# Decay and in-context-rate products of the RWKV steps as three fp32r products of high and low parts

## The chip, the cores and the metric

The kernel runs on one core of a Trainium2 chip, in one launch. The metric is the device time of one execution in microseconds (us); less is better. Runs are compared by their median.

## The reference, cut to what matters

One RWKV-7 layer is followed by one dilated attention layer; both end in a gated MLP. The change touches the RWKV layer, where the decay and the in-context rate come out of small (rank 64) products:

```
xs = p + (prev - p) * mu                      # p: (T, ...) columns of the input projection
r, k, v, wd, ad, gd = split(xs, ...)
w_log = -softplus(-(w0 + tanh(wd) @ w2)) - 0.5    # w2: (64, 768)
decay = exp(-exp(w_log))
a = sigmoid(a0 + ad @ a2)                     # a2: (64, 768)
g = sigmoid(gd) @ g2                          # g2: (128, 768)
# 12 heads of 64, T = 512 tokens: S = S * w_t + sa (kk_t a_t)^T + v_t k_t^T ; y_t = S r_t
```

All tensors are f32.

## The kernel before

Features lie on the 128 partitions and the 512 tokens along the free dimension. The 12 heads are worked on in six pairs, 128 features each. `step(j, front, back, post, fill)` is written out per engine: in step j the *front* of pair j (projections of k, r, v, decay, rate, normalised keys, Gram products) runs beside the *back* of pair j-1 (inverse of the triangular system, state chain) and the *post* of pair j-2 (normalisation and gate). Steps 0 to 5 have a front, steps 1 to 6 a back. Each engine runs its own list in program order; semaphores, counted up, order the engines against each other.

**The products.** `lora` holds, on partitions 0 to 63, tanh(wd), and on 64 to 127, ad; `ws` holds the two matching weight blocks of the pair, 128x128. `lora_products(j, back)` multiplies the upper half into one PSUM bank (decay) and the lower into another (rate), each with 64 contraction rows, 128 output rows and 512 columns. Both are fp32 products of the raw values. The products of pair 0 are made at the start of step 0; those of pair j+1 at the end of step j, after the last Gram evictions (`gr_ev`), and followed in steps 1 to 4 by the last output product `outputs_state(j, 7)` and then by the quarters of the next projection. ScalarE reads the two banks first thing in the next step (`w_sig`, `a_sig`).

**Parts.** In `split_product` and `quarter`, for the big projections, a product of f32 values is made as three fp32r products: high x high, high x low, low x high. The high part is a copy rounded to fp32r (`copy`, L1327, on ScalarE; L2522 on GpSimd) and the low part the difference (`lower`, L1910, on VectorE; L2524 on GpSimd). The gate's product (`wg`, `sig_g`) and the bonus (`rrk`) already work on such parts, whose arrays (`sig_hi`, `sig_lo`, `wg_hi`, `wg_lo`, `rrk_hi`, `rrk_lo`) lie beside the arena of raw values. Semaphores `part_hi` and `part_lo` count high and low parts as they are made.

**The tail of a step.** On ScalarE: the own part of v (L1489), in step 0 the copies of `sig_hi` and `blk_r`, the `rrk_hi` copy, then the two copies of PQ out of PSUM (L1597), which `state_terms` on TensorE waits for, then the state updates (L1485). On VectorE: the shifted part of v (L1977), in step 0 `sig_lo`, then `rrk_lo`, then in steps with a back the additions into MT (L2156) and Rp (L2161), and the Gram evictions (L2170), two for each half of the Gram products. TensorE makes the first Gram half, turns two tiles to tokens, and begins the second half only after the first two evictions.

**Loads.** The DMA queue of SyncE loads `ws` for pair j+1 (L505) once the products of pair j are made and after the wait for the gate product of step j (L514, L515).

Of the kernel before, what the change touches and what calls it, by code (L numbers as in the profile page):

```python
# [32 lines left out]
F32R = mybir.dt.float32r  # L33
# [4 lines left out]
P = 128  # L38
HP = P // 2
T = 512  # L40
# [5 lines left out]
PAIRS = 6  # L46
# [87 lines left out]
def trunk(nc, xT, memT, consts, params, ropes, masks, w_small, w_mem, w_pairs, w_ring, outT):  # L134
    ctx = ExitStack()
    with ctx:
# [5 lines left out]
        def sem(name):  # L142
            if name not in made:
                made[name] = ctx.enter_context(nc.semaphore(name))
            return made[name]


        def tensor(group, name, shape, dt=F32):
            return group.enter_context(nc.sbuf_tensor(name, shape, dt))
# [20 lines left out]
        with ExitStack() as rwkv_layer:  # L170
            h_lo = tensor(rwkv_layer, "h_lo", [P, KD, T], F32R)
            h_hi = tensor(rwkv_layer, "h_hi", [P, KD, T], F32R)
            q_hi = tensor(rwkv_layer, "q_hi", [P, OSLOTS, QW], F32R)
            q_lo = tensor(rwkv_layer, "q_lo", [P, OSLOTS, QW], F32R)
            arena = tensor(rwkv_layer, "arena", [P, ARENA])
            sig_hi = tensor(rwkv_layer, "sig_hi", [P, T], F32R)[:, :]
            sig_lo = tensor(rwkv_layer, "sig_lo", [P, T], F32R)[:, :]
            wg_hi = tensor(rwkv_layer, "wg_hi", [P, P], F32R)[:, :]
            wg_lo = tensor(rwkv_layer, "wg_lo", [P, P], F32R)[:, :]
            rrk_hi = tensor(rwkv_layer, "rrk_hi", [P, T], F32R)[:, :]  # L180
            rrk_lo = tensor(rwkv_layer, "rrk_lo", [P, T], F32R)[:, :]
            blk_r = tensor(rwkv_layer, "blk_r", [P, P], F32R)[:, :]
# [81 lines left out]
        def part(*shape):  # L264
            n = int(np.prod(shape))
            a = arena[:, at[0]:at[0] + n]
            at[0] += n
            assert at[0] <= ARENA, at[0]
            if len(shape) == 2:
                a = a.rearrange("p (a b) -> p a b", b=shape[1])  # L270
            if len(shape) == 3:
                a = a.rearrange("p (a b c) -> p a b c", b=shape[1], c=shape[2])
            if len(shape) == 4:
                a = a.rearrange("p (a b c d) -> p a b c d", b=shape[1], c=shape[2], d=shape[3])
            return a


        lora, sig_g = part(T), part(T)
        ws, wg = part(P), part(P)
# [56 lines left out]
        bank = [psum[:, i, :] for i in range(8)]  # L336
# [61 lines left out]

        def krv_bank(t, back):
            return (2, 3, 6 if back else 2)[t]  # L400

        def decay_bank(back):
            return 3 if back else 0
# [14 lines left out]
        def tokens(c, p):  # L418
            return slice(2 * c * CHUNK + p * CHUNK, 2 * c * CHUNK + (p + 1) * CHUNK)

        def head(hh):

            return slice(HD * hh, HD * hh + HD)
# [151 lines left out]
        def _(pe):  # L575
            def mm(out, lhsT, rhs, first=True, last=True):
                return nc.tensor.matmul(out, lhsT, rhs, start=first, stop=last, skip_group_check=True)  # L577
# [147 lines left out]
            def two(c):  # L725
                return [(p, hh) for p in range(2) for hh in range(2)]
# [163 lines left out]

            def lora_products(j, back):

                pe.wait_ge(sem("ws_in"), 16 * j + 16)
                for i in range(2):
                    mm(bank[(decay_bank, lora_bank)[i](back)][:, :], ws[head(i), :], lora[head(i), :]).then_inc(sem("lora_mm"), 1)

            def step(j, front, back, post, fill):

# [10 lines left out]
                for v in range(LEVELS):  # L909
                    if back:  # L910
                        inverse_y(j, v, post)
                    fill(2 + 2 * v)
                    if back:
                        inverse_d(j, v)
                    if v == 2 and front:
                        pe.wait_ge(sem("kk_sq"), j + 1)
                        pe.wait_ge(sem("a_sig"), j + 1)
                        if back:
                            pe.wait_ge(sem("w1_sb"), j)
                        else:  # L920
                            pe.wait_ge(sem("ma_y"), 2)
                        for c in range(CP):
                            for p, hh in two(c):
                                q = mm(bank[hh][head(p), c:c + 1], sc1[head(hh), tokens(c, p)], ones[head(hh), 0:1])
                        q.then_inc(sem("kkss_mm"), 1)
                    fill(3 + 2 * v)
                    if v == 1 and post:
                        y_to_features(j)
                    if v == 2 and back:
                        pe.wait_ge(sem("part_lo"), 2 * j + 1)  # L930
                        if post:
                            pe.wait_ge(sem("y_ln"), j - 1)
                        mm(bank[6][:, :], wg_hi, sig_hi, True, False)
                        mm(bank[6][:, :], wg_hi, sig_lo, False, False)
                        mm(bank[6][:, :], wg_lo, sig_hi, False, True).then_inc(sem("g_mm"), 1)
                        pe.wait_ge(sem("w1_sb"), j)
                        mm(bank[7][:, :], blk_r, rrk_hi, True, False)
                        mm(bank[7][:, :], blk_r, rrk_lo, False, True).then_inc(sem("bonus_mm"), 1)
# [383 lines left out]
        def _(act):  # L1322
# [3 lines left out]
            def copy(out, in_):  # L1326
                return nc.scalar.activation(out, in_, ACT.Copy)  # L1327
# [160 lines left out]
            def own_part(dst, b, j, k, sig):  # L1488
                nc.scalar.activation(dst, bank[b][:, :], ACT.Identity, scale=dcol(j, k)).then_inc(sem(sig), 1)  # L1489

            def step(j, front, back, post):
# [90 lines left out]
                if front:  # L1582
                    act.wait_ge(sem("krv_mm"), 3 * j + 3)
                    if back:
                        act.wait_ge(sem("bonus"), j)
                    own_part(vx, krv_bank(2, back), j, MUV, "own")
                    if not back:
                        mem_output(0, 3)
                        copy(sig_hi, sig_g).then_inc(sem("part_hi"), 1)
                        copy(blk_r, blk)  # L1590
                    act.wait_ge(sem("rk"), j + 1)
                    copy(rrk_hi, rrk).then_inc(sem("part_hi"), 1)
                if back:
                    for i in range(2):
                        act.wait_ge(sem("pq_mm"), 2 * j + (i - 1))
                        first = 4 - 4 * i
                        copy(PQ[:, :, 2 * i:2 * i + 2, :, :].rearrange("p h c a d -> p h (c a d)"), psum[:, first:first + 2, 0:2 * P])\  # L1597
                            .then_inc(sem("pq_sb"), 1)
                    state(j, 1)
                    state(j, 2)  # L1600
# [293 lines left out]
        def _(dve):  # L1894
# [13 lines left out]
            def lower(dst, src, high, sig):  # L1908

                V.tensor_tensor(dst, src, high.bitcast(F32), ALU.subtract).then_inc(sem(sig), 1)  # L1910
# [139 lines left out]
            def step(j, front, back, post):  # L2050
# [54 lines left out]
                    V.tensor_tensor(y[:, bass.ds(j - 2, 1), :], yln.unsqueeze(1), gate.unsqueeze(1), ALU.mult)\  # L2105
                        .then_inc(sem("y_out"), 1)
                if back:
                    dve.wait_ge(sem("part_hi"), 2 * j + 1)
                    lower(wg_lo, wg, wg_hi, "part_lo")
                    inverse_add(j, 2)  # L2110
                if front:
# [34 lines left out]
                if front:  # L2146
                    dve.wait_ge(sem("own"), 3 * j + 5)
                    shifted(vx, bank[krv_bank(2, back)], pcol(j, MUV), "shifted")
                    if not back:
                        dve.wait_ge(sem("part_hi"), 1)  # L2150
                        lower(sig_lo, sig_g, sig_hi, "part_lo")
                    dve.wait_ge(sem("part_hi"), 2 * j + 2)
                    lower(rrk_lo, rrk, rrk_hi, "part_lo")
                if back:
                    dve.wait_ge(sem("rp_mm"), j)
                    V.tensor_tensor(MT.rearrange("p (c w) d -> p w c d", w=2),  # L2156
                                    psum[:, 0:2, :].rearrange("p w (c a d) -> p w c a d", a=2, d=HD)[:, :, :, 0, :],
                                    ident64.unsqueeze(1).unsqueeze(1).to_broadcast([P, 2, CP, HD]), ALU.add).then_inc(sem("mt_sb"), 1)
                    dve.wait_ge(sem("r_in"), j)
                    rp = Rp.rearrange("p (c w) t -> p w c t", w=2)  # L2160
                    V.tensor_tensor(rp, psum[:, 0:2, :].rearrange("p w (c a t) -> p w c a t", a=2, t=CHUNK)[:, :, :, 1, :], rp, ALU.add)\  # L2161
                        .then_inc(sem("rp_sb"), 1)
# [619 lines left out]
```

## Time and profile before

| | |
|---|---|
| median of 3 runs | 1329.87 us (1327.86 to 1330.13) |
| profiled execution, its own time | 1330.66 us |
| its span | 1328.90 us |
| mean granted TensorE clock | 0.998 |
| TensorE busy | 97% of the span |
| VectorE, ScalarE, GpSimd busy | 60%, 45%, 28% |
| steps 0 to 6 | about 72 to 335 us of the span |

Busy time is the union of an engine's instructions; matmuls overlap one another, so a matmul of 0.39 us may be followed by the next start after 0.23 us. The time from one start to the next is what an instruction costs its engine.

### The profile page before, as it was taken

Reading aid. Unit: us, or ns where it says so; the run is one execution under the profiler, and the core shown is the slowest. Engines: PE = TensorE matmul, PEld = TensorE weight load, DVE = VectorE, ACT = ScalarE, POOL = GpSimd, SP = SyncE. Lnnn points to the kernel's source line nnn. Section 1 sums busy time; section 2 is a strip of 40 time slices with the busy share of each in tenths; the row PEclk is TensorE's granted clock in tenths of the full one; section 3 lists DMA queues with packets and bytes.
Section 4 is the critical chain, followed back from the end, with each engine's and each line's share of the span. In section 5 each row is a group of like instructions: output and inputs, shape, how many; then the busy total and the mean of one; then the engine's idle time right before and its main releaser. Section 6 shows DMA issues by size and latency. Waiting matters only on the chain.

```text
span 1328.9 us, 25887 instructions
## 1 busy us (share of the span) xinstructions
PE 1288.9 (97%) x10448; PEld 1025.5 (77%) x10448; DVE 798.9 (60%) x1130; ACT 596.2 (45%) x952; POOL 375.6 (28%) x342
## 2 busy tenths in 40 slices
PE   6998999998999999999999999999999999999999
PEld 5876777776478888888888888776778888888887
DVE  4876667765467665346664448648576662366642
ACT  6575645563244443124444445547554441244421
POOL 4469767784420110001111146330211100011100
PEclk9999999999999999999999999999999999999999
DMA  8110111104023333233332242211123332233331
GB/s 321 48 35 18 54 54 39 54 22 174 20 80 95 97 104 127 69 92 96 96 125 82 91 142 81 64 49 33 33 96 95 96 130 91 80 95 95 119 111 39
DMA packets 30045, 114.22 MB, mean 86 GB/s; under 512 B 3456, under 2 KB 5248, under 8 KB 29184
## 3 DMA queue, kind: packets, MB, share of 16 engines
q1 hardware_dynamic: 29952, 112.89, 26.0%
q8 instruction: 70, 1.15, 0.4%
q14 instruction: 23, 0.19, 0.0%
HBM read 110.78 MB, written 2.10 MB: 85 GB/s over the span
## 4 chain that ended last, share of the span: by engine, by line
PE 84%; DVE 6%; ACT 3%; issue 2%; POOL 1%; DVEq 0%; POOLq 0%; ACTq 0%
PE bank L577 83%; PE bank L1247 1%; DVE head_stat L2300 1%; POOL w_lo L2647 1%; DVE arena L1924 1%; ACT arena L1444 0%; DVE sin_part L2290 0%; DVE cos_part L2317 0%; POOL roped L2639 0%; DVE in_lo L1935 0%; DVE cos_part L2286 0%; ACT w_hi L1327 0%; PE bank L1131 0%; ACT arena L1327 0%; PE bank L1154 0%
## 5 line engine op out<-in xcount | busy, mean ns | idle before, releaser
L1327 ACT ACTIVATE w_hi<-ring 128x1024 fp32r<-128x1024 f32 (+1 forms) x144 | 162.3, 1127 | 261.8 <-PE bank L577 261.8
L577 PE MATMUL bank<-in_hi,w_hi 128*128 128x512 f32 x704 | 274.9, 390 | 0.9 <-DVE in_lo L1935 0.9
L577 PE MATMUL bank<-in_hi,w_lo 128*128 128x512 f32 x704 | 273.9, 389 | 0.0
L577 PE MATMUL bank<-in_lo,w_hi 128*128 128x512 f32 x704 | 273.9, 389 | 0.0
L1910 DVE TENSOR_TENSOR w_lo<-ring,w_hi 128x1024 fp32r<-128x1024 f32 (+1 forms) x124 | 165.2, 1332 | 64.9 <-ACT w_hi L1327 64.6
L2622 POOL TENSOR_TENSOR z_raw<-silu,conv 128x512 f32<-128x512 f32 x40 | 51.5, 1288 | 538.5 <-DVE conv L2241 503.4
L577 PEld LDWEIGHTS bank<-in_hi,w_hi 128*128 128x128 f32 x704 | 132.1, 188 | 29.5 <-DVE in_lo L1935 1.3
L577 PEld LDWEIGHTS bank<-arena 64*64 64x64 f32 (+2 forms) x4064 | 111.0, 137 | 56.1 <-issue 41.9
L577 PEld LDWEIGHTS bank<-in_lo,w_hi 128*128 128x128 f32 x704 | 132.1, 188 | 27.8 <-issue 0.5
L577 PEld LDWEIGHTS bank<-in_hi,w_lo 128*128 128x128 f32 x704 | 132.1, 188 | 27.6
L577 PE MATMUL bank<-arena 64*64 64x64 f32 (+4 forms) x4064 | 134.5, 240 | 14.1 <-issue 6.8
L2241 DVE SCALAR_TENSOR_TENSOR conv<-up_raw,par,conv 128x511 f32<-128x511 f32 (+1 forms) x176 | 131.8, 749 | 18.1 <-DVE conv L2241 9.8
L577 PE MATMUL bank<-z_hi,w_hi 128*128 128x512 f32 x352 | 137.5, 391 | 0.1
L577 PE MATMUL bank<-z_lo,w_hi 128*128 128x512 f32 x352 | 137.1, 389 | 0.0
L577 PE MATMUL bank<-z_hi,w_lo 128*128 128x512 f32 x352 | 136.9, 389 | 0.0
L2198 DVE TENSOR_TENSOR x<-bank,x 128x512 f32<-128x512 f32 x48 | 33.1, 690 | 111.5 <-PE bank L577 111.5
L1910 DVE TENSOR_TENSOR z_lo<-z_raw,z_hi 128x512 f32 (+1 forms) x44 | 30.5, 692 | 97.8 <-ACT z_hi L1327 97.8
L1691 ACT ACTIVATE conv<-up_raw,par 128x512 f32<-128x512 f32 x88 | 71.2, 809 | 40.1 <-DVE up_raw L2233 39.7
L1327 ACT ACTIVATE z_hi<-z_raw 128x512 f32 (+1 forms) x44 | 27.8, 632 | 134.0 <-POOL z_raw L2622 123.2
L1327 ACT ACTIVATE arena<-bank 128x512 f32<-128x512 f32 (+1 forms) x84 | 47.8, 586 | 72.8 <-PE bank L577 61.5
L577 PEld LDWEIGHTS bank<-z_hi,w_hi 128*128 128x128 f32 x352 | 66.1, 188 | 15.5 <-DVE z_lo L1910 1.8
L577 PEld LDWEIGHTS bank<-z_hi,w_lo 128*128 128x128 f32 x352 | 66.1, 188 | 13.8
(276 smaller groups left out, 2171.1 us busy)
## 6 DMA issues: line engine op xcount, KB each, us to landing
ring<-w_ring SPq DMA_DIRECT2D x119, 512.0 KB, 3.5
ring<-w_ring SPq DMA_DIRECT2D x32, 704.0 KB, 4.1
ring<-w_pairs SPq DMA_DIRECT2D x18, 512.0 KB, 3.6
arena<-w_mem SPq DMA_DIRECT2D x2, 2048.0 KB, 19.7
arena<-w_ring SPq DMA_DIRECT2D x4, 512.0 KB, 5.0
x<-xT SPq DMA_DIRECT2D x1, 2048.0 KB, 10.3
outT<-x SPq DMA_DIRECT2D x8, 256.0 KB, 2.0
mask<-masks SPq DMA_DIRECT2D x1, 1536.0 KB, 6.8
```

The source lines that it names most:

```text
L577: return nc.tensor.matmul(out, lhsT, rhs, start=first, stop=last, skip_group_check=True)
L1247: m = nc.tensor.transpose(psum[:, 4:7, :].rearrange("p b t -> p (b t)")[:, at:at + P], sm[n % 3][:, b, q * P:(q + 1) * P], ident)
L1327: return nc.scalar.activation(out, in_, ACT.Copy)
L1691: nc.scalar.activation(conv[:, 2 * b + s, :], up_raw[:, 2 * b + s, :], ACT.Identity, scale=tap(l, tile, 2), bias=tap(l, tile, 3)).then_inc ...
L1910: V.tensor_tensor(dst, src, high.bitcast(F32), ALU.subtract).then_inc(sem(sig), 1)
L1924: V.reciprocal(rs, rs).then_inc(sem("hn_rc"), 1)
L2198: V.tensor_tensor(x[:, m, :], bank[out_bank(e, m)][:, :], x[:, m, :], ALU.add).then_inc(sem("x_up"), 1)
L2241: V.scalar_tensor_tensor(out=c[:, lag:T], in0=u[:, 0:T - lag], scalar=tap(l, 2 * p + (2 * HALF * half + s), 2 - lag), in1=c[:, lag:T], op0 ...
L2300: V.tensor_reduce(head_stat[:, g % 2, r, 0:h1], per_head(square_of(r)[:, 0:h1 * HD]), AX.X, ALU.add)\
L2622: G.tensor_tensor(z_raw[:, b, :], silu[:, b, :], conv[:, 2 * b + 1, :], ALU.mult).then_inc(sem("z_raw"), 1)
L2647: G.tensor_tensor(w_lo[:, n % 2, 0:w], ring[:, n % SLOTS, 0:w], w_hi[:, n % 2, 0:w].bitcast(F32), ALU.subtract).then_inc(sem("w_lo"), 1)
```

## The change

Products of pairs 1 to 5 are made from parts: six fp32r products on 64 rows in place of two fp32 ones, the two halves in turn. The product of pair 0 stays as it is. `lora_hi` and `lora_lo` are made once, in the tail of step 0, `ws_hi` and `ws_lo` in the tail of each of the steps 0 to 4 for the pair that follows. The low parts now lie in the same memory as the raw values that they are made from (the arena begins where they begin), those of `sig` and `wg` too; the room that this frees holds `lora_hi` and `ws_hi`. The counts of `part_hi` and `part_lo` are renumbered: three per step, with `gate_parts`, `bonus_parts` and `rank_parts`.

```diff
+            with ExitStack() as lows:
+                lora_lo = tensor(lows, "lora_lo", [P, T], F32R)[:, :]
+                sig_lo = tensor(lows, "sig_lo", [P, T], F32R)[:, :]
+                ws_lo = tensor(lows, "ws_lo", [P, P], F32R)[:, :]
+                wg_lo = tensor(lows, "wg_lo", [P, P], F32R)[:, :]
             arena = tensor(rwkv_layer, "arena", [P, ARENA])
+            lora_hi = tensor(rwkv_layer, "lora_hi", [P, T], F32R)[:, :]
             sig_hi = tensor(rwkv_layer, "sig_hi", [P, T], F32R)[:, :]
-            sig_lo = tensor(rwkv_layer, "sig_lo", [P, T], F32R)[:, :]
+            ws_hi = tensor(rwkv_layer, "ws_hi", [P, P], F32R)[:, :]
             wg_hi = tensor(rwkv_layer, "wg_hi", [P, P], F32R)[:, :]
-            wg_lo = tensor(rwkv_layer, "wg_lo", [P, P], F32R)[:, :]
...
+        def gate_parts(j):
+            return 3 * j + (2 if j <= PAIRS - 1 else 1)
+        def bonus_parts(j):
+            return 3 * j + 3
+        def rank_parts(j):
+            return 3 * j + 4
...
             def lora_products(j, back):
-                pe.wait_ge(sem("ws_in"), 16 * j + 16)
+                out = [bank[b(back)][:, :] for b in (decay_bank, lora_bank)]
+                if j == 0:
+                    pe.wait_ge(sem("ws_in"), 16)
+                    for i in range(2):
+                        mm(out[i], ws[head(i), :], lora[head(i), :]).then_inc(sem("lora_mm"), 1)
+                    return
+                pe.wait_ge(sem("part_lo"), rank_parts(j - 1))
                 for i in range(2):
-                    mm(bank[(decay_bank, lora_bank)[i](back)][:, :], ws[head(i), :], lora[head(i), :]).then_inc(sem("lora_mm"), 1)
+                    mm(out[i], ws_hi[head(i), :], lora_hi[head(i), :], True, False)
+                for i in range(2):
+                    mm(out[i], ws_hi[head(i), :], lora_lo[head(i), :], False, False)
+                for i in range(2):
+                    mm(out[i], ws_lo[head(i), :], lora_hi[head(i), :], False, True).then_inc(sem("lora_mm"), 1)
...
# ScalarE, tail of the step
                     if not back:
                         mem_output(0, 3)
                         copy(sig_hi, sig_g).then_inc(sem("part_hi"), 1)
+                        copy(lora_hi, lora).then_inc(sem("part_hi"), 1)
                         copy(blk_r, blk)
                     act.wait_ge(sem("rk"), j + 1)
                     copy(rrk_hi, rrk).then_inc(sem("part_hi"), 1)
+                    if j < PAIRS - 1:
+                        act.wait_ge(sem("ws_in"), 16 * j + 32)
+                        act.wait_ge(sem("lora_mm"), 2 * j + 2)
+                        copy(ws_hi, ws).then_inc(sem("part_hi"), 1)
...
# VectorE, tail of the step
                     if not back:
-                        dve.wait_ge(sem("part_hi"), 1)
+                        dve.wait_ge(sem("part_hi"), 2)
                         lower(sig_lo, sig_g, sig_hi, "part_lo")
-                    dve.wait_ge(sem("part_hi"), 2 * j + 2)
+                        dve.wait_ge(sem("lora_mm"), 2)
+                        lower(lora_lo, lora, lora_hi, "part_lo")
+                    dve.wait_ge(sem("part_hi"), bonus_parts(j))
                     lower(rrk_lo, rrk, rrk_hi, "part_lo")
+                    if j < PAIRS - 1:
+                        dve.wait_ge(sem("part_hi"), rank_parts(j))
+                        lower(ws_lo, ws, ws_hi, "part_lo")
```

The gate's product and `wg_lo` wait for `gate_parts(j)` in place of `2 * j + 1`.

## Rows read from the trace of the kernel before

**Rows 1.** The page, part 1: busy us, share of the span, instructions of each engine.
```profile
PE 1288.9 (97%) x10448; PEld 1025.5 (77%) x10448; DVE 798.9 (60%) x1130; ACT 596.2 (45%) x952; POOL 375.6 (28%) x342
```
**Rows 2.** Windows, steps 2 to 4: us; PE, PEld, DVE, ACT, POOL busy; PEclk; DMA.
```profile
153.50:194.90 41.40, 39.49 (x927) 30.51 (x925) 28.95 (x51) 23.28 (x46) 30.07 (x35) 1.00 0.14 45
194.90:237.60 42.70, 40.66 (x927) 31.72 (x925) 29.48 (x51) 23.43 (x46) 30.94 (x35) 0.96 0.13 43
237.60:278.20 40.60, 39.10 (x927) 30.33 (x925) 29.87 (x51) 23.25 (x46) 31.23 (x35) 1.00 0.13 45
```
**Rows 3.** Timeline, end of step 0: start, duration, instruction [idle before it <- releaser].
```profile
112.79 1.13 PE L577 MATMUL bank<-arena 64*128 64x512 f32 x4 [0.48 <-DVE arena L2170]
...
113.85 0.50 PE L577 MATMUL bank<-h_hi,last_slot 128*128 128x512 f32 x1
...
114.19 0.39 PE L577 MATMUL bank<-h_lo,last_slot 128*128 128x512 f32 x1
114.19 0.19 PEld L577 LDWEIGHTS bank<-h_hi,end 128*128 128x128 f32 x1
114.42 0.40 PE L577 MATMUL bank<-h_hi,end 128*128 128x512 f32 x1
```
**Rows 4.** Timeline, tail of step 2, ScalarE.
```profile
182.79 0.62 ACT L1327 ACTIVATE rrk_hi<-arena 128x512 fp32r<-128x512 f32 x1
183.31 1.07 ACT L1327 ACTIVATE arena<-bank 128x512 f32<-128x512 f32 x2
```
**Rows 5.** Timeline, tail of step 2, TensorE.
```profile
184.59 3.16 PE L577 MATMUL bank<-arena 64*64 64x64 f32 x156 [0.52 <-issue]
```
**Rows 6.** Timeline, step 6, TensorE, the same place.
```profile
322.31 0.69 PE L577 MATMUL bank<-arena 64*64 64x64 f32 x32 [0.20 <-issue]
```
**Rows 7.** Timeline, tail of step 0, ScalarE.
```profile
106.29 0.64 ACT L1327 ACTIVATE sig_hi<-arena 128x512 fp32r<-128x512 f32 x1
106.81 0.32 ACT L1327 ACTIVATE blk_r<-cst 128x128 fp32r<-128x128 f32 x1
107.01 0.64 ACT L1327 ACTIVATE rrk_hi<-arena 128x512 fp32r<-128x512 f32 x1
```
**Rows 8.** Timeline, step 2, SyncE's DMA queue.
```profile
173.45 0.33 SPq L505 DMA_DIRECT2D arena<-w_small  x1
```
**Rows 9.** DMA issues by line: KB each, median us to landing.
```profile
arena<-w_small SPq DMA_DIRECT2D x12, 64.0 KB, 1.8
```
**Rows 10.** Timeline, tail of step 2, VectorE.
```profile
183.59 0.81 DVE L1910 TENSOR_TENSOR rrk_lo<-arena,rrk_hi 128x512 fp32r<-128x512 f32 x1
186.58 0.69 DVE L2156 TENSOR_TENSOR arena<-bank,cst 128x512 f32<-128x512 f32 x1 [2.18 <-PE bank L577]
```
**Rows 11.** Timeline, the wg_lo subtraction in steps 1, 2 and 6.
```profile
127.22 1.38 DVE L1910 TENSOR_TENSOR wg_lo<-arena,wg_hi 128x128 fp32r<-128x128 f32 x1
...
170.59 0.83 DVE L1910 TENSOR_TENSOR wg_lo<-arena,wg_hi 128x128 fp32r<-128x128 f32 x1
...
335.02 0.28 DVE L1910 TENSOR_TENSOR wg_lo<-arena,wg_hi 128x128 fp32r<-128x128 f32 x1
```
**Rows 12.** Timeline, tail of step 0, VectorE.
```profile
106.96 1.04 DVE L1910 TENSOR_TENSOR sig_lo<-arena,sig_hi 128x512 fp32r<-128x512 f32 x1
107.92 1.10 DVE L1910 TENSOR_TENSOR rrk_lo<-arena,rrk_hi 128x512 fp32r<-128x512 f32 x1
108.94 1.28 DVE L2170 TENSOR_TENSOR arena<-bank,arena 128x512 f32<-128x512 f32 x2
```
**Rows 13.** Timeline, tail of step 0, TensorE, both Gram halves.
```profile
107.01 1.10 PE L577 MATMUL bank<-arena 64*64 64x128 f32 x32 [1.66 <-DVE arena L1977]
...
110.27 1.10 PE L577 MATMUL bank<-arena 64*64 64x128 f32 x32 [1.23 <-DVE arena L2170]
```
**Rows 14.** Windows, end of step 3; columns as in rows 2.
```profile
228.00:232.00 4.00, 2.79 (x137) 2.29 (x126) 2.44 (x4) 0.85 (x3) 2.46 (x4) 1.00 0.02 4
232.00:236.00 4.00, 3.69 (x102) 3.69 (x106) 1.26 (x2) 1.68 (x6) 0.00 (x0) 0.57 0.02 4
```

More of the change, by code:

```diff
@@ L929, in step @@
                     if v == 2 and back:
-                        pe.wait_ge(sem("part_lo"), 2 * j + 1)
+                        pe.wait_ge(sem("part_lo"), gate_parts(j))
                         if post:
@@ L2107, in step @@
                 if back:
-                    dve.wait_ge(sem("part_hi"), 2 * j + 1)
+                    dve.wait_ge(sem("part_hi"), gate_parts(j))
                     lower(wg_lo, wg, wg_hi, "part_lo")
```

## The prediction, written before the result was known

> **What bounds the kernel now.** I read the page's busy table first: TensorE is busy 97% of the span, the next engine 60% [rows 1]. I took the chain of waits and the list of waits to find where TensorE stands still. A change reaches the end if it adds or removes TensorE time or TensorE idle time. The decay and in-context-rate products are in the RWKV steps, so I next cut that stretch by step. Steps 2, 3 and 4 do the same work in 41.40, 42.70 and 40.60 us, with TensorE busy all but 1.5 to 2.0 us of each [rows 2]. Step 3 is long because the granted clock fell there (0.96 in the row). Nothing later in the program slackens: what a step gains or loses arrives at the end. Then I read TensorE's timeline for the product itself and for each idle stretch, and, where it was idle, the timelines of ScalarE and VectorE beside it. The reader is to see that most work of the other engines is hidden, but that in two places, the tail of step 0 and the tail of each later step, TensorE stands waiting for exactly the engine to which the change adds work.
>
> **The products themselves.** Only the five products made for steps 1 to 5 change; the first keeps its form. One now is four matmul records (two fp32 products, each in two passes). It starts at 112.79 and the next work starts at 113.85: 1.06 us [rows 3]. The four together are busy 1.13 us, while a single 128-row fp32r record is already drawn as 0.39 to 0.50 [rows 3]; two of the four run at a time, so the 64-row halves lie side by side, each pair of records in a slot of 0.53 us. The change issues six fp32r products, the two halves in turn. The trace has no fp32r product on 64 rows. The nearest rows are the 128-row ones behind it: starts at 113.85, 114.19 and 114.42, so 0.34 us behind the first and 0.23 us behind the next [rows 3].
> - If the halves still run side by side: three slots, 0.34 + 0.23 + 0.23 = 0.80 us, a gain of 0.26 per step. If the 0.34 doesn't show, 3 x 0.23 = 0.70, a gain of 0.36: the favourable bound.
> - If fp32r halves run one after the other: 0.34 + 5 x 0.23 = 1.50, a loss of 0.44 per step: the other bound.
> I take the first, since side-by-side running is what the nearest row in shape shows: 5 x -0.26 = -1.3 us (bounds -1.8 and +2.2).
>
> Each half now gets new weights three times. In the 128-row rows the weight load of the next product begins with the running matmul and is over 0.04 us before that product starts (load of 0.19 us at 114.19, next start 114.42) [rows 3], so I price the loads at nothing. The Trainium skill (TensorE: Matmul & The Clock Gate, Part 3, "What overlaps and what doesn't") says that weight loads overlap running matmuls only where the row group differs, while its text above that also allows the background weight buffer. The rows side with the second. By the first, each slot would carry its own load, and the result stands among the rivals.
>
> **The high part of the weights, on ScalarE, in steps 1 to 4.** A copy of 128x128 is put between the rrk copy and the two copies of PQ. ScalarE has no slack there: rrk_hi starts at 182.79, PQ follows at 183.31 without idle time and ends at 184.38 [rows 4]; TensorE, done with its work, starts the state terms at 184.59 after 0.52 us of idle [rows 5]. The idle is filed under "issue", but it belongs to this chain: in step 6, where ScalarE has no own part and no rrk copy ahead of PQ, it is only 0.20 [rows 6]. ScalarE is charged per start, not per duration: the 128x128 blk_r copy starts at 106.81 and the next at 107.01, 0.20 us [rows 7]. So +0.20 x 4 = +0.8 us. Everything queued behind it (PQ, the state updates) moves with it. It also waits for the weights to land; the load is issued at 173.45 [rows 8] and lands in 1.8 us [rows 9], some 7.5 us ahead of the copy, and in step 0 more. Its other wait, for the last product, was met at the end of the step before. With that cover gone, each us would be a us of TensorE.
>
> **The low part of the weights, on VectorE, in steps 1 to 4.** It stands behind rrk_lo (183.59 + 0.81) and ahead of the addition into MT, which starts at 186.58 after 2.18 us of idle [rows 10]. A 128x128 subtraction takes 0.28 us alone, 0.83 to 1.38 where GpSimd works too [rows 11]. All of these fit: nothing. If it did not fit, MT would be late and the state chain with it. The product's new wait on the low part is met some 8 us early; the DMA queue's waits and order stay, and no DMA is added, so I price both at nothing.
>
> **The tail of step 0, on both engines.** Here VectorE is the path: sig_lo at 106.96, rrk_lo at 107.92, then the Gram evictions at 108.94 with no idle between [rows 12], for which TensorE waits 1.23 us before its second Gram half at 110.27 [rows 13]. The first Gram half, whose results they read, is over by 108.11. Three things are put ahead of those evictions:
> - sig_lo now waits for two ScalarE copies. sig_hi starts at 106.29 and was over at 106.93; the lora_hi copy would take blk_r's place at 106.81 and last 0.64, to 107.45 [rows 7]. sig_lo starts 0.5 us later.
> - lora_lo, as large as sig_lo, whose successor starts 0.96 later. Its duration of 1.04 holds GpSimd's share; an eviction of the same size behind it is 0.64 (two in 1.28), which I take as the lower bound [rows 12].
> - ws_lo, 128x128. Alone about 0.2, but beside GpSimd such an operation took 0.83 and 1.38 [rows 11], and GpSimd splits weights all through this tail. I take 0.6, between the ends but nearer to 0.83, since both engines are busy here.
> Sum 0.5 + 1.0 + 0.6 = +2.1 us; bounds 0.5 + 0.6 + 0.2 = 1.3 and 0.5 + 1.0 + 1.3 = 2.8. No slack follows: TensorE waits again for VectorE at 112.79 [rows 3], and step 1 has no other idle until its own tail. The idle of 1.23 becomes 3.3 us. The copies that ScalarE makes later are covered: it has nothing to do from rrk_hi's end until TensorE has turned the first tile behind the Gram half, so after 108.11.
>
> **Sum.** -1.3 + 0.8 + 2.1 = +1.6 us. The profiled execution took 1330.66 (span 1328.90 and 1.76 around it), 0.8 above the median of 1329.87. I lay the sum on the median: **1331.5 us**, 0.12% above. The runs shown of one kernel lie 2.3 us apart, so I call 0.2% (2.7 us) the least that a measurement tells from no change: faster is below 1327.2, slower above 1332.5.
>
> **The rivals.**
> 1. *The clock falls once more.* In the kernel before it fell to 0.57 over the 4 us from 232, after 4 us in which TensorE was busy 2.79 [rows 14]; that is part of the time at 1.2 GHz and part at 2.4. Steps 2 and 4 kept 1.00 [rows 2]. Step 3 is 1.3 us longer than step 2 and 2.1 longer than step 4; of this 0.1 and 0.5 are more idle time of TensorE (span less busy) [rows 2], so a fall costs 1.2 to 1.6, say 1.4. In step 0 the change leaves TensorE idle for 3.3 us on end, more than any single stretch of idle in the steps before. For: that is a barer stretch than the one that made it fall. Against: two idle stretches of 1.66 and 1.23 there [rows 13] brought no fall. Time: 1331.5 + 1.4 = 1332.9. The Trainium skill (the same page, "Why this matters for your kernels") also warns that idle gaps between bursts bring the slow clock; the trace agrees for one place only.
> 2. *The six products gain nothing, and the kernel is slower.* Place: the end of steps 0 to 4. If the fp32r halves run one after the other, each product costs +0.44: -1.3 becomes +2.2, and 1329.87 + 2.2 + 0.8 + 2.1 = 1335.0. It decides once a product takes over 1.02 us: 2.9 of additions less 5 x 0.04 is then 2.7, the bound of 0.2%. For: no row shows two fp32r products side by side. Against: the fp32 ones run so. A milder form is that loads are not hidden inside a half: 3 x (0.19 + 0.23) = 1.26 per product, +1.0 in all, 1333.8; this is what the page's first rule above gives.
> 3. *The additions are mostly hidden, and the clock does not fall in step 3.* Step 0 at its lower bound (1.3), the products at -1.8, the tails +0.8, and the fall of step 3 gone (-1.4), because the steps lie elsewhere in time: -1.1, so 1328.8. For: the runs before reach down to 1327.86. Against: nothing in the change shortens an idle stretch.
> 4. *The change does nothing that is seen*: gains and losses cancel at the product's -1.8 and step 0's 1.3: +0.3, 1330.2. It is the near side of my own case.
>
> **How the numbers follow.** Forecast, with the near side of 4: 0.44. Rival 1: 0.24. Rival 2: 0.20 (0.12 for 1335.0, 0.08 for 1333.8). Rival 3: 0.12. Slower: all of rival 2, six in ten of rival 1 (0.14) and a tenth of the forecast (0.05): 0.39. Faster: a third of rival 3: 0.04. Within 0.2%: 0.57. The range runs from 1329.0, just above rival 3, to 1335.0 at rival 2; that leaves out about 0.15. The forecast's own range, from its bounds, is 1330.2 to 1332.6.
>
> **What would show it.** In the profile after: six fp32r records of 64 rows per product, in pairs a few ns apart, and 0.8 us from the first to the next work (1.5, and single starts, for rival 2). At each tail of steps 1 to 4 the idle before the state terms at 0.72 instead of 0.52, in step 5 unchanged. In step 0 the idle before the second Gram half at 3.3 instead of 1.23, with VectorE busy without break from sig_lo to the evictions. The MT addition still behind idle time of VectorE. The forecast is wrong if ws_lo collides with GpSimd for more than 1.3 us, if the copy of ws ever waits for its load, or if the granted clock differs between the two.

## The result, and the profile after

| | before | changed |
|---|---|---|
| median | 1329.28 us (1327.60 to 1330.68, 10 runs) | 1332.28 us (1330.86 to 1334.97, 10 runs) |
| profiled execution | 1330.66 us, span 1328.9 | 1331.92 us, span 1330.1 |

The changed kernel takes 1.0021 times as long (95% interval 1.0012 to 1.0029): +3.0 us between the medians. It is slower, clear of no change. Whether by more than the 0.2% that I had drawn as the line is open, since the interval reaches to both sides of it; the time itself, 1332.28, lies under my bound of 1332.5, because the median of before came out 0.6 us lower than the 1329.87 that I had laid the sum on. The two profiled executions lie only 1.3 us apart, since that of before was one of its long ones; the experiments show why.

TensorE's timeline, tail of step 0 and the product of pair 1, changed kernel (start, duration, instruction, idle before it; against [rows 3, 13]):

```profile
107.27 1.10 PE L594 MATMUL bank<-arena 64*64 64x128 f32 x32 [1.65 <-DVE arena L2009]
...
113.01 1.10 PE L594 MATMUL bank<-arena 64*64 64x128 f32 x32 [3.71 <-DVE arena L2207]
113.94 1.79 PE L594 MATMUL bank<-cst,arena 64*64 64x64 f32 x64
115.66 0.80 PE L594 MATMUL bank<-lora_hi,ws_hi 64*128 64x512 f32 x2
116.25 0.63 PE L594 MATMUL bank<-lora_lo,ws_hi 64*128 64x512 f32 x2
116.68 0.63 PE L594 MATMUL bank<-lora_hi,ws_lo 64*128 64x512 f32 x2
117.24 0.62 PE L594 MATMUL bank<-h_hi,last_slot 128*128 128x512 f32 x1
```

VectorE in the same stretch (against [rows 12]):

```profile
107.75 1.12 DVE L1942 TENSOR_TENSOR sig_lo<-arena,sig_hi 128x512 fp32r<-128x512 f32 x1 [0.62 <-ACT lora_hi L1354]
108.80 1.21 DVE L1942 TENSOR_TENSOR lora_lo<-arena,lora_hi 128x512 fp32r<-128x512 f32 x1
109.93 1.09 DVE L1942 TENSOR_TENSOR rrk_lo<-arena,rrk_hi 128x512 fp32r<-128x512 f32 x1
110.95 0.81 DVE L1942 TENSOR_TENSOR ws_lo<-arena,ws_hi 128x128 fp32r<-128x128 f32 x1
111.68 1.28 DVE L2207 TENSOR_TENSOR arena<-bank,arena 128x512 f32<-128x512 f32 x2
```

This execution runs 0.27 us later from early on. The evictions start at 111.68 against 108.94, so 2.47 us later, and TensorE's idle grows by the same: 3.71 for 1.23. The parts can be read off the starts: 0.52 of waiting for lora_hi, 1.13 for lora_lo, 0.73 for ws_lo, and 0.09 by which sig_lo became slower.

ScalarE in the tail of step 2 (against [rows 4]):

```profile
186.30 0.62 ACT L1354 ACTIVATE rrk_hi<-arena 128x512 fp32r<-128x512 f32 x1
186.82 0.30 ACT L1354 ACTIVATE ws_hi<-arena 128x128 fp32r<-128x128 f32 x1
187.02 1.07 ACT L1354 ACTIVATE arena<-bank 128x512 f32<-128x512 f32 x2
```

VectorE there (against [rows 10]), with `ws_lo` and, behind idle time, the addition into MT:

```profile
187.94 0.81 DVE L1942 TENSOR_TENSOR ws_lo<-arena,ws_hi 128x128 fp32r<-128x128 f32 x1
190.30 0.69 DVE L2193 TENSOR_TENSOR arena<-bank,cst 128x512 f32<-128x512 f32 x1 [1.55 <-PE bank L594]
```

TensorE there, and a whole product at the end of that step, with one of its weight loads (against [rows 3, 5]):

```profile
188.30 2.85 PE L594 MATMUL bank<-arena 64*64 64x64 f32 x152 [0.71 <-issue]
...
197.48 0.50 PE L594 MATMUL bank<-lora_hi,ws_hi 64*128 64x512 f32 x2
197.59 0.19 PEld L594 LDWEIGHTS bank<-lora_lo,ws_hi 64*128 64x128 f32 x2
197.82 0.40 PE L594 MATMUL bank<-lora_lo,ws_hi 64*128 64x512 f32 x2
198.06 0.39 PE L594 MATMUL bank<-lora_hi,ws_lo 64*128 64x512 f32 x2
198.38 0.33 PE L594 MATMUL bank<-arena 64*64 64x64 f32 x4
```

The copy takes one start of 0.20 us, and TensorE's idle is 0.71 where it was 0.52. The six records start in three pairs; from the first to the next work it is 0.90 us, against 1.06.

Busy time by stretch, the four microseconds of the idle and the four behind them (columns as in rows 2; the last but two is the granted clock):

```profile
110.00:114.00 4.00, 0.99 (x38) 0.99 (x41) 2.96 (x5) 0.45 (x1) 3.04 (x5) 1.00 0.00 0
114.00:118.00 4.00, 4.00 (x79) 3.05 (x70) 1.98 (x3) 1.46 (x2) 2.37 (x2) 0.57 0.00 0
```

TensorE was busy 0.99 of the first four, and in the next four the granted clock averages 0.57, part at 1.2 GHz and part at 2.4: the fall that rival 1 named. It shows in the rows above too: the turned tiles take 1.79 us where they took 1.11 at full clock, the first pair of the product is drawn as 0.80, and the product takes 1.58 us to the next work (115.66 to 117.24) where it takes 0.90 in the later steps. Step 3 keeps its clock this time (against [rows 2, 14]), which is why the two profiled executions differ by so little:

```profile
198.40:239.60 41.20, 38.95 (x931) 30.59 (x929) 31.34 (x52) 23.52 (x47) 31.25 (x35) 1.00 0.14 45
```

### The profile page after: what moved, and what is told of

The parts are those of the page before. It is cut to its first block, busy times and chain, and to the rows that moved or that the text cites. A ratio compares the mean times of both kernels' runs of the same rounds, so it can differ in the third digit from the quotient of the medians.

```text
span 1330.1 us, 25924 instructions
## 1 busy us (share of the span) xinstructions
PE 1288.3 (97%) x10458; PEld 1026.5 (77%) x10458; DVE 808.0 (61%) x1136; ACT 597.5 (45%) x958; POOL 375.8 (28%) x342
## 3 DMA queue, kind: packets, MB, share of 16 engines
q8 instruction: 70, 1.15, 0.4%
## 4 chain that ended last, share of the span: by engine, by line
PE 85%; DVE 5%; ACT 3%; issue 2%; POOL 0%; DVEq 0%; POOLq 0%; ACTq 0%
PE bank L594 84%; PE bank L1274 1%; DVE arena L1956 1%; ACT arena L1471 0%; DVE sin_part L2327 0%; DVE cos_part L2354 0%; DVE in_lo L1967 0%; PE bank L1158 0%; DVE head_stat L2337 0%; ACT w_hi L1354 0%; ACT arena L1354 0%; PE bank L1181 0%; DVE x L2235 0%; DVE stat L2034 0%; DVE cos_part L2323 0%
## 5 line engine op out<-in xcount | busy, mean ns | idle before, releaser
L594 PEld LDWEIGHTS bank<-arena 64*64 64x64 f32 (+2 forms) x4044 | 108.2, 136 | 56.6 <-issue 39.2
L594 PE MATMUL bank<-arena 64*64 64x64 f32 (+4 forms) x4044 | 128.1, 237 | 16.5 <-issue 5.7
L1354 ACT ACTIVATE z_hi<-z_raw 128x512 f32 (+1 forms) x44 | 27.8, 632 | 134.1 <-POOL z_raw L2659 123.2
```

## The experiments

Ratios are to the kernel before, measured on the same chip in turn; the median of before was 1329.99 us beside the first four, 1329.33 beside the next three and 1329.14 beside the last four.

**The ws_hi copy moved ahead of the own part of v** (steps 1 to 4).

```diff
+                    if back and j < PAIRS - 1:
+                        act.wait_ge(sem("ws_in"), 16 * j + 32)
+                        act.wait_ge(sem("lora_mm"), 2 * j + 2)
+                        copy(ws_hi, ws).then_inc(sem("part_hi"), 1)
                     act.wait_ge(sem("krv_mm"), 3 * j + 3)
...
                     copy(rrk_hi, rrk).then_inc(sem("part_hi"), 1)
-                    if j < PAIRS - 1:
+                    if not back:
```

> The changed kernel with the ws_hi copy of steps 1 to 4 moved on ScalarE from behind the rrk copy to ahead of the own part of v, where ScalarE stands idle for 3.6 us. Theory (the copy is a start of 0.20 us on the path to PQ): the idle of TensorE before the state terms goes from 0.71 back to 0.52 in steps 1 to 4, the time falls by 4 x 0.2 = 0.8 us, from 1332.3 to about 1331.5. Rival (the idle is an issue stall of TensorE that only looks like a wait): the idle stays at 0.71 and the time at 1332.3. Step 0 as in the changed kernel, with 3.7 us of idle, by either.

Median 1332.10 us, ratio 1.0013 (1.0003 to 1.0023). In its timeline the same place of step 2 has the old idle again:

```profile
188.09 2.12 PE L594 MATMUL bank<-arena 64*64 64x64 f32 x103 [0.52 <-issue]
```

The four idle stretches read 0.52 each. So what the profile files under "issue" there is a wait for ScalarE, and it holds each start ahead of PQ in full. Whether the 0.8 us also comes off the time is not shown. The median fell by 0.2 where 0.8 was expected, inside an interval 2.7 us wide, and steps 1 to 4 take 163.3 us together in this profile, against 163.8 and 163.0 in two of the changed kernel.

**The parts made in step 1.** The product of pair 1 stays plain (`if j <= 1`), `lora_hi` and `lora_lo` are made in step 1 ahead of the own part of v, and no ws parts in step 0.

```diff
-                if j == 0:
-                    pe.wait_ge(sem("ws_in"), 16)
+                if j <= 1:
+                    pe.wait_ge(sem("ws_in"), 16 * j + 16)
...
# ScalarE, and likewise VectorE with lower(lora_lo, lora, lora_hi)
+                    if j == 1:
+                        act.wait_ge(sem("lora_mm"), 4)
+                        copy(lora_hi, lora).then_inc(sem("part_hi"), 1)
```

> The product of pair 1 stays an fp32 product of the raw values, and lora_hi and lora_lo are made in the middle of step 1, where ScalarE and VectorE are idle; no ws parts in step 0. Pairs 2 to 5 as in the changed kernel. Theory (nearly all of the loss is VectorE's and ScalarE's added work in the tail of step 0): idle before the second Gram half back to 1.23, the time is 1329.3 before, less 4 x 0.16 for four shorter products, plus 4 x 0.2 for the ws_hi copies: 1329.4, same as before. Rival (each step costs, through products and copies): the loss of 3.0 falls only by a fifth, to 1331.7.

Median 1328.81 us, ratio 0.9989 (0.9980 to 0.9999), a little better than the 1.0001 that I expected, which lies just outside; the paragraph on the clock of the single runs says why. TensorE's timeline:

```profile
111.24 1.10 PE L594 MATMUL bank<-arena 64*64 64x128 f32 x32 [1.23 <-DVE arena L2210]
...
113.75 1.13 PE L594 MATMUL bank<-arena 64*128 64x512 f32 x4 [0.48 <-DVE arena L2210]
```

The idle is 1.23 again. With the work of step 0 gone and four of the five shorter products kept, with their ScalarE copies, the loss is gone, and with it the fall of the clock behind the idle: step 0 carried it.

**The wait of step 0 filled with matmuls.** Twelve fp32r matmuls into an unused bank, which the output doesn't need.

```diff
                     if front and c == 3:
+                        if not back:
+                            for n in range(12):
+                                mm(bank[5][:, :], h_hi[:, n % 4, 0:P], h_hi[:, n % 8, :])
                         gram(j, 1, 0)
```

> The changed kernel with twelve fp32r matmuls of 128x512 into a bank that nobody reads, put on TensorE in step 0 between the turned tiles and the second Gram half: 2.8 to 2.9 us of work inside the idle stretch of 3.7 us, so nothing gets later by it. They add work that the output doesn't need. Theory A (the loss is the delay alone): the time stays at 1332.3, whatever the clock does. Theory B (the long idle stretch makes the granted clock fall in step 0 and part of the loss is that): clock 1.00 from 105 to 120 us, the product of pair 1 in 0.9 instead of 1.58 us, and the time 0.8 to 1.5 lower, 1330.8 to 1331.5.

TensorE's timeline of this version, tail of step 0:

```profile
109.38 3.06 PE L594 MATMUL bank<-h_hi 128*128 128x512 f32 x12
113.15 1.10 PE L594 MATMUL bank<-arena 64*64 64x128 f32 x32 [0.71 <-DVE arena L2210]
114.07 1.11 PE L594 MATMUL bank<-cst,arena 64*64 64x64 f32 x64
115.67 0.50 PE L594 MATMUL bank<-lora_hi,ws_hi 64*128 64x512 f32 x2 [0.48 <-DVE arena L2210]
```

The Gram half starts where it started before the filling, with 0.71 of idle left; the granted clock stays at 1.00, the turned tiles take 1.11 and the product is short. From the start of pair 1's product to that of pair 2's it is 0.5 us less than in the changed kernel. But the median is 1333.07, ratio 1.0026 (1.0016 to 1.0036): not the gain of theory B. I repeated the pair on one chip.

> The changed kernel, unchanged, on one chip with the filled version below. Expected: ratio to the kernel before 1.0021 again, within 1.001 to 1.003; in its profile 3.7 us of idle in step 0 and a fall of the granted clock right behind it.

> The changed kernel with twelve matmuls in the idle stretch of step 0, as in the first such run; they add work that the output doesn't need. The fall of the clock there cost 0.6 to 0.7 us by the steps' lengths in three profiles. Theory (it is part of the loss): this one is 0.6 us faster than the changed kernel on the same chip, ratio 1.0016. Rival (what the clock gives back is lost again in issue stalls further on, or the matmuls delay the Gram half): equal or slower, 1.0021 to 1.0026.

Changed: median 1332.61, ratio 1.0030 (1.0018 to 1.0042). Filled: 1332.77, ratio 1.0025 (1.0013 to 1.0038). The profile of the changed one has the fall again (clock 0.57 over the four us from 112), the filled one has none there but one near 322 (busy time by stretch, columns as in rows 2):

```profile
320.00:324.00 4.00, 3.52 (x64) 2.18 (x65) 2.04 (x4) 1.21 (x3) 2.33 (x3) 0.76 0.33 81
324.00:328.00 4.00, 4.00 (x100) 1.96 (x98) 2.28 (x4) 1.60 (x4) 4.00 (x5) 0.82 0.88 315
```

So filling brings the clock back and not the time. By the steps' lengths the fall costs 0.6 us in the first pair of profiles and 0.8 in the second (steps 0 and 1 together: 80.7 us in both of the changed kernel, 80.1 and 79.8 filled). But steps 2 to 4 take 124.2 and 123.9 us filled, against 123.2 in both profiles of the changed kernel (123.2 to 123.7 in its near variants), so what was won is lost again there, as the rival had it. What makes them longer I did not test; the twelve matmuls themselves may do it. The delay alone, 2.5 us, is no less with the wait filled.

**The halves one behind the other in the list.** The same six products, ordered by half.

```diff
                 for i in range(2):
                     mm(out[i], ws_hi[head(i), :], lora_hi[head(i), :], True, False)
-                for i in range(2):
                     mm(out[i], ws_hi[head(i), :], lora_lo[head(i), :], False, False)
-                for i in range(2):
                     mm(out[i], ws_lo[head(i), :], lora_hi[head(i), :], False, True).then_inc(sem("lora_mm"), 1)
```

> The six products in the other order: the three of the upper half, then the three of the lower. Theory (a product starts side by side only with its neighbour in the list): single starts, 1.5 us or more per product in place of 0.9, 5 x 0.6 = +3.0, about 1335.3. Rival (TensorE pairs the halves itself, as the fp32 products before, whose two passes of one half stood together in the list and yet ran two and two): pairs as before, 0.9 us, time 1332.3.

Median 1332.41 us, ratio 1.0019 (1.0010 to 1.0028): no change. The theory fell, the rival stands. TensorE's timeline, end of step 2:

```profile
196.87 0.51 PE L594 MATMUL bank<-lora_hi,ws_hi 64*128 64x512 f32 x2
197.21 0.40 PE L594 MATMUL bank<-lora_lo,ws_hi 64*128 64x512 f32 x2
197.44 0.40 PE L594 MATMUL bank<-lora_hi,ws_lo 64*128 64x512 f32 x2
197.77 0.33 PE L594 MATMUL bank<-arena 64*64 64x64 f32 x4
```

In the list no product stands beside its like, and yet high x high of both halves start within 10 ns, and so on. It was 7 ns or less with the halves in turn. "List" is the order in which the kernel issues them; what puts them side by side, no trace shows.

**Off the path, with parts and without.** Two versions with the same two moves: `rrk_hi` (and `ws_hi`) copied ahead of the own part of v in steps 1 to 5, and `sig_lo` and `rrk_lo` of step 0 made behind all evictions. The first builds on the version with the parts made in step 1, the second on the kernel before.

```diff
# ScalarE
+                    if back:
+                        act.wait_ge(sem("bonus"), j)
+                        act.wait_ge(sem("rk"), j + 1)
+                        copy(rrk_hi, rrk).then_inc(sem("part_hi"), 1)
+                    if 0 < j < PAIRS - 1:                      # version with parts alone
+                        act.wait_ge(sem("ws_in"), 16 * j + 32)
+                        act.wait_ge(sem("lora_mm"), 2 * j + 2)
+                        copy(ws_hi, ws).then_inc(sem("part_hi"), 1)
                     act.wait_ge(sem("krv_mm"), 3 * j + 3)
...
# VectorE: what stood behind the shifted part of v is lows(j, back)
+                    if back:
+                        lows(j, back)
...
                         .then_inc(sem("b_tok"), 1)
+                    if not back:
+                        lows(j, back)
```

> The version with the parts made in step 1 (product of pair 1 plain), and with what stands on the path moved off it: in steps 1 to 5 rrk_hi and ws_hi are copied ahead of the own part of v, where ScalarE is idle for 3.6 us; in step 0 sig_lo and rrk_lo come behind all evictions, where VectorE is idle for 2.1 us. Theory (the copies ahead of PQ and the subtractions ahead of the evictions are charged to TensorE one for one): idle before the state terms from 0.72 to 0.2 or less in steps 1 to 5, idle before the second Gram half from 1.23 to 0.4; against the kernel before -0.65 for four shorter products, 5 x -0.4 = -2.0, -0.8 in step 0: -3.5 us, ratio 0.9974. Rival (something else ends at the same time as the copies, the second product of PQ or an issue stall): the idle stays at about 0.5 and the ratio is 0.9989 to 0.9995.

> The kernel before, with fp32 products throughout, and the same two moves (rrk_hi early in steps 1 to 5, sig_lo and rrk_lo behind the evictions in step 0). Theory: all the gain of the moves without that of the products: -2.8 us against the kernel before, ratio 0.9979, that is 0.65 us behind the version with parts; in the trace each product takes 1.06 instead of 0.90 us and nothing else differs. Rival (the parts cost somewhere I don't see): this one is faster than the version with parts.

With parts: median 1326.30, ratio 0.9978 (0.9968 to 0.9988), faster than both kernels, 3.0 us under the kernel before. Without: 1327.47, ratio 0.9989 (0.9980 to 0.9998). TensorE, tail of step 2, with parts:

```profile
181.21 5.19 PE L594 MATMUL bank<-arena 64*64 64x128 f32 x220
186.57 0.64 PE L594 MATMUL bank<-cst,arena 64*64 64x64 f32 x28 [0.17 <-DVE arena L2211]
...
187.93 0.29 PE L594 MATMUL bank<-cst,arena 64*64 64x64 f32 x4 [0.45 <-issue]
```

The idle ahead of the state terms is gone altogether: the group runs through. But there is idle under "issue" behind it, 0.45 here and 0.84 in step 3, where the second profile of the kernel before has none. In step 0 the idle before the second Gram half is 0.54. The two versions lie 1.2 us apart, where the products' lengths (0.90 against 1.06, four of them) give 0.65; their intervals overlap, so the order of the two is likely and its size open. Both gained less than I expected of them (0.9974 and 0.9979), the second by more than its interval.

**The kernel before, a second profile.**

> The kernel before, unchanged, for a second profile. If the fall of the granted clock near 232 us belongs to the kernel, it is there again and costs 1.2 to 1.6 us in step 3; if it is a matter of the single execution, it is elsewhere or absent and step 3 takes 40.6 to 41.4 us. The idle stretches of step 0 (1.65, 1.23, 0.48) and of the tails (0.52) are the same either way. In step 0, where no stretch is longer than 1.7 us, no fall is expected, while the three kernels with 3.7 us of unfilled idle there all show one at 113 to 117 us.

One run: 1327.85 us, span 1326.1. No fall of the clock in the steps; the same stretch of step 3 as in [rows 14]:

```profile
228.00:232.00 4.00, 2.96 (x130) 2.46 (x121) 2.03 (x4) 1.75 (x5) 1.95 (x3) 1.00 0.01 4
232.00:236.00 4.00, 4.00 (x123) 2.88 (x116) 1.98 (x3) 1.72 (x6) 1.41 (x2) 1.00 0.02 4
```

Step 3 takes 41.0 us in it, not 42.7. So the fall near 232 doesn't come in every execution. Nor does it look like a matter of the execution alone: the version without parts, off the path, has one at nearly the same place (below), and none of the ten profiles with parts has one in step 3.

```profile
228.00:232.00 4.00, 3.21 (x115) 3.07 (x107) 0.15 (x1) 1.92 (x5) 0.65 (x1) 0.75 0.02 4
```

Beside the second profile of the kernel before, the changed kernel's span is 4.0 us longer, and its product of pair 1 starts 2.55 us later counted from the first product.

**lora_hi and lora_lo last in step 0** (copied behind rrk_hi, made behind rrk_lo, with the waits to match).

> In step 0 lora_hi is copied last but one on ScalarE and lora_lo made behind rrk_lo on VectorE, so that sig_lo waits for sig_hi alone, as before the change. Theory (0.5 us of step 0's delay is that wait, the rest the two subtractions): idle before the second Gram half 3.2 in place of 3.7 us. Rival (VectorE and GpSimd take turns, so an earlier start only shifts who waits): it stays at 3.6 to 3.7.

**All four subtractions of step 0 behind the first two evictions.**

```diff
# VectorE, in the loop over the Gram halves
                                             ... ALU.mult).then_inc(sem("gr_ev"), 1)
+                        if half == 0 and not back:
+                            lows(j, back)          # sig_lo, lora_lo, rrk_lo, ws_lo
```

> The changed kernel with all four subtractions of step 0 behind the first two Gram evictions. Theory (TensorE waits for VectorE's queue, wherever the subtractions stand in it): idle before the second Gram half 0.5 us, but 2.5 to 3 us in front of the product of pair 1, whose start comes about 0.9 us earlier than in the changed kernel (115.4 with respect to the same start of the first product, 75.47: 114.8). Rival (the second wait is covered): the product starts 3 us earlier, at 112.7.

TensorE's timeline, tail of step 0, with lora_hi and lora_lo last:

```profile
112.24 1.92 PE L594 MATMUL bank<-arena 64*64 64x128 f32 x32 [3.01 <-DVE arena L2212]
```

The same with the evictions first:

```profile
109.79 1.10 PE L594 MATMUL bank<-arena 64*64 64x128 f32 x32 [0.54 <-DVE arena L2211]
110.71 1.11 PE L594 MATMUL bank<-cst,arena 64*64 64x64 f32 x64
114.47 0.50 PE L594 MATMUL bank<-lora_hi,ws_hi 64*128 64x512 f32 x2 [2.65 <-DVE arena L2211]
```

In the first the idle is 3.01, not 3.71: the wait of sig_lo for lora_hi was worth 0.5, and the four subtractions took 3.76 us in place of 3.93. One run, 1332.4 us. In the second the wait is not removed but stands elsewhere: 0.54 before the Gram half and 2.65 before the product, which starts 1.1 us earlier than in the changed kernel. One run, 1329.46 us; the clock did not fall in it. VectorE's queue sets the end of step 0, wherever the subtractions stand in it, until they leave the step.

**The clock of the single runs.** The mean granted clock of every run of the experiments and of the changed kernel is known. It reads 1.000 for each profile without a fall in the steps, and 0.998 or 0.999 for each with one. That lets the kernels be compared at the same clock, with the caution that runs picked so may differ in other ways too:

| | runs at 1.000 | their median | median of all |
|---|---|---|---|
| kernel before, beside the first four | 17 of 35 | 1328.7 | 1330.0 |
| parts made in step 1 | 12 of 12 | 1328.8 | 1328.8 |
| wait filled | 11 of 12 | 1333.0 | 1333.1 |
| kernel before, beside the next three | 12 of 21 | 1328.3 | 1329.3 |
| off the path, with parts | 9 of 9 | 1326.3 | 1326.3 |
| off the path, without | 4 of 12 | 1327.0 | 1327.5 |

The kernel before has falls of its own in about half of its runs, and they are in its median: its eight runs at 0.997 in the first row have a median of 1332.2. The version with the parts made in step 1 is level with it at the same clock, +0.1 us, as the sum of its expectation had it; its ratio of 0.9989 is the falls that it doesn't have. The moves off the path gain 2.0 us with parts and 1.3 without, where I expected 3.5 and 2.8; the 0.7 between the two is what the products' lengths give. The changed kernel reads 1.000 in 3 of its 16 runs, the filled one in 17 of 20, and yet the filled one stands 4.3 us above the kernel before at the same clock.

## Why the prediction came out as it did

I forecast 1331.5 us, no change that can be told, with 0.57 for that and 0.39 for slower. Measured: 1332.28, +3.0 where I had +1.6. The range held it and the mechanism was right in each place; the delay of step 0 was undersized, the gain of the products oversized, and the clock's part I had put among the rivals. That the time came out only 0.8 us from the forecast is partly luck, since the median of before was 0.6 lower than the one I started from. One number of the forecast doesn't follow from its bounds: the products at -1.3, the tails at +0.8 and step 0 at its 2.8 give 1332.2 as the upper end of its own range, not 1332.6.

| step of the sum | forecast | measured in the traces |
|---|---|---|
| five products | -1.3 (0.80 each) | -0.8 (0.90 each) |
| ws_hi copies, four tails | +0.8 | +0.8 (0.71 for 0.52) |
| ws_lo in the tails | 0 | 0 (MT still behind 1.55 us of VectorE's idle) |
| tail of step 0 | +2.1 | +2.5 (3.71 for 1.23) |
| clock in step 0 | 0, rival 1 at +1.4 | +0.6 |
| sum | +1.6 | +3.1 |

That 3.1 meets the 3.0 between the medians is partly luck too. Against the profile of the kernel before that has no fall in step 3, the changed kernel's span is 4.0 us longer: the 3.1, 0.2 that is there before the first product, and 0.7 in steps 1 to 3, where new idle stretches under "issue" stand in the tails (0.33 in step 2, 0.72 in step 3). The medians lie closer, since about half of the runs of before in the experiments carry a fall of their own.

**The products.** Side by side, as taken. The oversized gain is in the last slot: 0.33 and 0.23 stand as the 128-row rows gave them, but from the third pair to the next work it is 0.31 to 0.33 at full clock in every trace, not 0.23. Rival 2 fell in both forms: the halves overlap, and the loads are hidden inside a half. The Trainium skill (TensorE: Matmul & The Clock Gate, Part 3, "What overlaps and what doesn't") says that weight loads overlap running matmuls only where the row group differs. The trace disagrees: the load of both halves at 197.59 runs beside the matmuls of both halves that began at 197.48, and the pairs start 0.34 and 0.23 us apart, as the 128-row products do.

**The tails.** The idle is exact, and the move of the copy ahead of v shows what it waits for; that it reaches the time is not shown. The reading by comparison with step 6 held [rows 6].

**Step 0.** The wait for lora_hi (0.52 for 0.5) was right. lora_lo took 1.13 for 1.0 and ws_lo 0.73 for 0.6: beside a busy GpSimd the small subtraction costs two thirds of the large one, where alone it costs a third (0.20 and 0.60), and 0.83, the nearest row, had been the better value than my 0.6. The bound of 2.8 held.

**The clock.** Rival 1 happened, as it should have been read: I gave it 0.24, though the idle it rests on was part of my own forecast. In all five profiles whose step 0 has an unfilled idle of 3.0 us or more, the clock fell at its end or right behind it (the changed kernel twice, the copy moved early, half by half, lora_hi last); in none of the eight others did it fall in step 0. The price was less than 1.4: 0.6 to 0.8 by the lengths of steps 0 and 1. Why it is less there than in step 3 (42.7 us against 41.0) is open, and that it reaches the median is not shown: the filled version is no faster. Rival 3's half, that the fall of step 3 goes, came true: none of the ten profiles with parts has it. In two of the three profiles of kernels without parts it is there, in the third it isn't, so it is in part a matter of the single execution.

What stays open is the last microsecond in either direction. Idle stretches of 0.2 to 1.6 us that the profile files under "issue" come and go between kernels in the tails of steps 2 to 6; I did not test what sets them. They also stand in the steps where the versions off the path gain less than the shorter waits had promised (0.45 and 0.84 with parts).

## What to carry to other kernels

A cheaper product is worth its difference in length, here 0.16 us, and each part made for it costs a start on another engine; so first ask where TensorE waits for that engine, and put the part where the engine itself is idle. The preparation in step 0, whose queue was already what TensorE waited for, cost three times what all the products gave; left for the next step, it cost nothing that shows. An idle stretch that is taken away in one place can come back in another, so look at the whole step. Compare runs at the same granted clock before reading a difference of one or two microseconds. And where the sum makes a long idle stretch of TensorE, count the clock's fall in the sum and not as a rival.

## What the runs showed of the hardware that I had not expected

- TensorE runs products on different row halves together even where two other products stand between them in the order in which the kernel issues them: with the kernel issuing them half by half, the six records still started two and two, 10 ns apart, 0.90 us in all.
- A 128x128 subtraction on VectorE takes 0.63 to 0.75 us from start to start beside the 128x256 operations of GpSimd, a 128x512 one 0.96 to 1.15 in step 0 and 0.66 to 1.06 in later tails, though alone such operations take 0.20 and 0.60. It isn't always VectorE that pays: with the evictions first, `sig_lo` took 0.60 and GpSimd's operation beside it 1.24, where its like takes 0.73.
- Two profiles of one unchanged kernel differ by 2.8 us in 1330, one with the clock at 1.2 GHz for part of step 3 and the other without. Over the 69 runs of that kernel beside the experiments the mean granted clock was 1.000 in 37 (median 1328.3 us) and 0.997 in 12 (1332.1).
